# Decay rows of the state-space heads: from 64 mask products to one-hot fp32r products on running sums

## The chip, the cores and the metric

The kernel runs on one core of a Trainium2 chip. The metric is the device time of one execution in microseconds (us), as the median of repeated runs: 1359.59 us for the kernel before (three runs, 1359.41 to 1360.41). Five engines work side by side, each on its own list of instructions: TensorE (PE, its weight loads are shown as PEld), VectorE (DVE), ScalarE (ACT), GpSimd (POOL) and SyncE (SP, here only a queue of transfers). They wait for one another by semaphores.

## The reference

One layer of a hybrid trunk over 256 tokens of width 1024: an input projection, a state-space mixer (SSD, 16 heads) beside a gated recurrence (RG-LRU), an output projection, cross-attention into 256 memory tokens, and a mixture of experts (32 experts, 4 for each token), each behind an RMS norm. The part that matters here is the decay matrix of the SSD heads:

```
dt = softplus(dt_raw + ssd_dt_bias);  a = -exp(ssd_a_log)
a_cs = cumsum(dt * a)                       # running sums over the tokens, for each head
seg = a_cs[l] - a_cs[s];  decay = exp(where(s <= l, seg, -inf))
y_diag = (C_l . B_s) * decay @ (x * dt)
```

The kernel takes all 256 tokens as one piece, in two tiles of 128. For a head it needs, in each of the 128 partitions (the tokens s), the whole row of running sums a_cs[l] along the free axis; the partition's own a_cs[s] is then subtracted as a scalar by partition, and the difference goes through min(., 0), exp, and a product with the masked C.B.

## The kernel before, in words

All dense weights (44 chunks of 1024 x 256) come by SP into a ring of three slots. ACT writes a rounded copy of each half chunk (`w_hi`, L557), POOL the remainder (`w_lo`, L467), and PE multiplies with both (`split_product`, lines L808, L820, L834). `w_hi` and `w_lo` have three buffers, so ACT's copy of a half waits until PE has used an older half. ACT, DVE, POOL and PE each run one written-out order.

The order around the change, in time:

- POOL starts with constants (L414 to L437), some transfers that it issues (L443, L447), the tables `half_mask` and `hot` (L450 to L459; `hot` holds a 32 x 32 identity in each quarter of the partitions), and then the `w_lo` loop.
- At 83 us, after eight projected chunks, PE makes the bank `cumsum`: running sums with tokens on partitions (L882, mask `tri` as stationary operand) and the total of the first tile (L883). Then it transposes the normed memory (`norm_turn(1)`, L784, four banks of PSUM named `norm1_0` to `norm1_3`), and goes on to the products of the RG-LRU gates (L892, banks `lru0` to `lru7`). PSUM has four such banks, used in turn, so each waits for the release of the fourth before it: `norm1_3` for `cumsum`, `lru0` for `norm1_0`.
- DVE, when the bank `cumsum` is there, makes `seg_bias` from it (L1338 to L1343), and then the low halves of the transposed memory (`norm_turned(1)`, L1255). The first L1255 waits for L1343. ACT writes the high halves (L543). Each pair of L1255 releases one of the banks `norm1_0` to `norm1_3`.
- DVE then carries the long RG-LRU scan (L1351 to L1364) and eight convolutions (L1323, L1326) up to 195 us.
- From 196 us come the heads, two at a time, q = 0 to 7. `decay_rows(q)` on PE (L926) fills the bank `rowsq`; DVE's `exponents(q)` (L1389) reads it; ACT takes the exponential (L643, L655); DVE multiplies it by the masked C.B (L1414); PE forms the output (`ssd_heads`, L941); DVE finishes it (L1422 to L1426). PE's order in turn q is: the projection of one chunk for keys and values (L808 or L820), `decay_rows(q + 1)`, `ssd_heads(q)`. `decay_rows(0)` and four products C.B (L951, L952, banks `cb0` to `cb3`, read by DVE in L1404) stand ahead of the first turn. ACT's order has the copy of the next half chunk, which waits for PE, ahead of each exponential.

`decay_rows` before makes 32 products in all: for each head and tile, the column of `dtA` of that head, broadcast to 128 columns, is the stationary operand, and `tri` the moving one. Each fp32 product stands as two records in the trace, 64 together.

Of the kernel before, what the change touches and what calls it, by code (L numbers as in the profile page):

```python
# [5 lines left out]
F32 = mybir.dt.float32  # L6
F32R = mybir.dt.float32r
I32 = mybir.dt.int32
ALU = mybir.AluOpType
# [3 lines left out]
P = 128  # L13
BANK = 512
D = 1024
S = 256
T = S // P
KT = D // P
EPS = 1e-6
HEADS = 16  # L20
# [59 lines left out]
def hybrid_trunk_kernel(nc, x, mem, norm_mix, w_in, ssd_conv_w, ssd_conv_b, ssd_dt_bias, ssd_a_log, ssd_d,  # L80
# [3 lines left out]
    with ExitStack() as ctx:  # L84
        def sb(name, shape, dt=F32):
            return ctx.enter_context(nc.sbuf_tensor(name, shape, dt))

        def sem(name):
            return ctx.enter_context(nc.semaphore(name))
# [39 lines left out]
        dtA = sb("dtA", [P, T, HEADS])  # L129
# [19 lines left out]
        bias_rows = sb("bias_rows", [P, D], F32R)  # L149
        bias_pick = sb("bias_pick", [P, 2, P], F32R)  # L150
        half_mask = sb("half_mask", [P, P])
        hot = sb("hot", [P, EXPERTS + SPILLS + 2])

        tri = mask3[:, 0:P]
        ones = mask3[:, P:2 * P]
# [43 lines left out]
        def misc_bank(name):  # L199
            return misc[:, MISC_AT[name] % 4, :]  # L200
# [9 lines left out]
        bias_hi, bias_lo, bias_picked, hot_filled = (sem(n) for n in ("bias_hi", "bias_lo", "bias_picked", "hot_filled"))  # L210
# [6 lines left out]
        misc_filled = sem("misc_filled")  # L217
# [4 lines left out]
        dve_step = sem("dve_step")  # L222
        sp_step, sp_act = sem("sp_step"), sem("sp_act")
        dtA_made, seg_made, rate_made = sem("dtA_made"), sem("seg_made"), sem("rate_made")
        padded, pad_filled, tap_done, convolved = sem("padded"), sem("pad_filled"), sem("tap_done"), sem("convolved")
        wide_freed = sem("wide_freed")
        silu_made = sem("silu_made")
# [24 lines left out]
        def wait_misc_free(pe, name):  # L252

            n = MISC_AT[name] - 4
            if n >= 0:
                name, who = MISC_USES[n]
                pe.wait_ge(misc_freed[who], frees(who, name))
# [154 lines left out]
        def _(pool):  # L412
# [32 lines left out]
            for q in range(4):  # L445
                half = q // 2
                pool.dma_start(bias_raw[32 * q:32 * (q + 1), :], b_gate_up[0][:, half * D:(half + 1) * D])\  # L447
                    .then_inc(raw_landed, 16)

            pool.memset(half_mask[:, :], 0.0).then_inc(hot_filled, 1)  # L450
            pool.memset(hot[:, :], 0.0).then_inc(hot_filled, 1)
            pool.wait_ge(hot_filled, 2)
# [320 lines left out]
        def _(pe):  # L773
# [74 lines left out]
            bank = misc_bank("params")  # L848
# [7 lines left out]
            for s in range(WIDE):  # L856
                in_chunk(0, s)
                if s == 0:
# [3 lines left out]
                    for k in range(KT):  # L862
                        for n, (a, w) in enumerate(((aT_hi, w_dt_hi), (aT_lo, w_dt_hi), (aT_hi, w_dt_lo))):
                            last = pe.matmul(misc_bank("dtT")[0:HEADS, 0:S], w[:, k, :], a[:, k, :],
                                             start=(k == 0 and n == 0), stop=(k == KT - 1 and n == 2))
# [14 lines left out]
            bank = misc_bank("cumsum")  # L880
            for t in range(T):
                pe.matmul(bank[:, t * HEADS:(t + 1) * HEADS], tri, dtA[:, t, :], start=True, stop=True)  # L882
            pe.matmul(bank[:, 2 * HEADS:3 * HEADS], ones, dtA[:, 0, :], start=True, stop=True).then_inc(misc_filled, 1)  # L883
            norm_turn(1)

            pe.wait_ge(gates_landed, 64)
# [1 line left out]
            for j in range(KT):  # L888
                wait_misc_free(pe, f"lru{j}")
                bank = misc_bank(f"lru{j}")  # L890
# [28 lines left out]
            def decay_rows(q):  # L919

                name = f"rows{q}"
                wait_misc_free(pe, name)
                for hh in range(2):
                    for t in range(T):
                        at = hh * S + t * P
                        last = pe.matmul(misc_bank(name)[:, at:at + P],  # L926
                                         dtA[:, t, 2 * q + hh:2 * q + hh + 1].broadcast_to([P, P]), tri,
                                         start=True, stop=True)
                last.then_inc(misc_filled, 1)

            def ssd_heads(q):
# [283 lines left out]
        def _(dve):  # L1215
# [121 lines left out]
            bank = misc_bank("cumsum")  # L1337
            dve.tensor_copy(seg_bias[:, 1, :], bank[:, 2 * HEADS:3 * HEADS]).then_inc(dve_step, 1)  # L1338
            steps[0] += 1
            dve.tensor_scalar(seg_bias[:, 0, :], bank[:, 0:HEADS], -1.0, None, ALU.mult)  # L1340
            dve.tensor_scalar(seg_bias[:, 2, :], bank[:, HEADS:2 * HEADS], -1.0, None, ALU.mult).then_inc(misc_freed["dve"], 1)
            dve.wait_ge(misc_freed["dve"], frees("dve", "cumsum"))
# [344 lines left out]
```

## Time and profile before

| | |
|---|---|
| median of three runs | 1359.59 us |
| the profiled execution's own time | 1360.36 us |
| its span, first to last instruction | 1358.6 us |
| around the span | 1.76 us |
| TensorE's mean granted clock | 0.98 of full speed |
| busy: PE, DVE, ACT, POOL | 89%, 29%, 18%, 17% |
| SSD heads (q = 0 to 7), from the trace | 196 to 263 us |
| experts, from the trace | from 403 us on |

Times are read from the trace of that execution, in us from the span's start. The timeline gives start and duration of an instruction, or of several of one line that follow each other (x count); behind it in brackets stands the engine's idle time ahead of it and what ended that. The chain of waits follows the work that ended last back to the start, each step to what released it; what is not in it had time to spare.

### The profile page before, as it was taken

The numbers are of one execution on the slowest core, as the hardware profiler recorded it, in microseconds if no ns is written. First come the engines' busy times: TensorE is split into PE (matmuls) and PEld (weight loads), VectorE is DVE, ScalarE is ACT, GpSimd is POOL, SyncE is SP. The second block draws the span as 40 slices with busy tenths as digits, with TensorE's granted clock in tenths as the row PEclk, the third lists the DMA queues.
The fourth block names the chain that finished last, engine by engine and source line by source line (L and its number), as shares of the span: only waits on it lengthen the run. The fifth ranks groups of instructions, "written<-read, shape, count | busy, mean of one in ns | idle before, by whom it ended". The sixth has DMA issues, their size and how long they took to land.

```text
span 1358.6 us, 16804 instructions
## 1 busy us (share of the span) xinstructions
PE 1204.8 (89%) x6542; PEld 650.2 (48%) x6542; DVE 396.9 (29%) x728; ACT 243.3 (18%) x371; POOL 236.2 (17%) x126
## 2 busy tenths in 40 slices
PE   5979769998989999999988988898998889898896
PEld 5978768898973343333423233232323233232323
DVE  2838997552341221111211011021111112111102
ACT  4466243345430000000000000000000000000001
POOL 6648655485420000000000000000000000000000
PEclk9989889998989998999999999999999999999999
DMA  7434433344698999999999999999999999999996
GB/s 222 155 94 153 126 123 98 122 158 151 223 361 333 385 413 419 417 416 420 414 423 414 420 416 417 418 415 422 414 422 414 419 418 416 420 415 422 414 420 239
DMA packets 121031, 454.55 MB, mean 335 GB/s; under 512 B 8728, under 2 KB 53984, under 8 KB 88224
## 3 DMA queue, kind: packets, MB, share of 16 engines
q1 hardware_dynamic: 118592, 451.01, 83.6%
q0 software_dynamic: 656, 1.85, 0.6%
q10 hardware_dynamic: 1744, 1.14, 0.3%
q8 instruction: 28, 0.46, 0.2%
q14 instruction: 11, 0.09, 0.0%
HBM read 452.92 MB, written 1.05 MB: 334 GB/s over the span
## 4 chain that ended last, share of the span: by engine, by line
PE 44%; DMA 20%; SPq 18%; DVE 13%; issue 3%; ACT 2%; POOL 1%; DVEq 0%; POOLq 0%; ACTq 0%
SPq L353 17%; PE misc L1107 16%; DMA ring<-in_w_down_dram 14%; PE misc L1160 8%; DMA ring<-in_w_gate_up_dram 6%; PE wide L834 5%; DVE xbc L1326 5%; PE wide L808 4%; PE misc L1079 2%; PE wide L1086 2%; DVE kT L1362 2%; DVE scratch L1414 1%; PE misc L1095 1%; PE wide L820 1%; DVE scratch L1595 1%
## 5 line engine op out<-in xcount | busy, mean ns | idle before, releaser
L1107 PE MATMUL misc<-ring,scratch 128*64 128x512 f32 x1984 | 452.5, 600 | 30.7 <-DMA ring<-in_w_gate_up_dram 29.9
L1107 PEld LDWEIGHTS misc<-ring,scratch 128*64 128x64 f32 x1984 | 131.6, 137 | 333.6 <-issue 229.3
L1160 PE MATMUL misc<-ring,scratch 128*64 128x512 f32 x1024 | 228.3, 595 | 28.0 <-DMA ring<-in_w_down_dram 17.0
L467 POOL TENSOR_TENSOR w_lo<-ring,w_hi 128x1024 fp32r<-128x1024 f32 x88 | 223.1, 2555 | 139.5 <-ACT w_hi L557 139.2
L1578 DVE TENSOR_SCALAR scratch<-misc 128x512 f32<-128x512 f32 x32 | 22.1, 692 | 519.1 <-PE misc L1107 519.1
L1160 PEld LDWEIGHTS misc<-ring,scratch 128*64 128x64 f32 x1024 | 74.8, 137 | 171.2 <-issue 156.4
L557 ACT ACTIVATE w_hi<-ring 128x1024 fp32r<-128x1024 f32 x88 | 92.2, 1054 | 110.3 <-PE wide L808 55.5
L808 PE MATMUL wide<-aT_hi,w_hi 128*128 128x256 f32 x384 | 82.9, 299 | 18.3 <-ACT w_hi L557 17.5
L808 PE MATMUL wide<-aT_lo,w_hi 128*128 128x256 f32 x384 | 81.4, 295 | 0.0
L1079 PE MATMUL misc<-scratch,xn 128*128 128x128 f32 x544 | 67.1, 283 | 12.7 <-DVE scratch L1579 10.4
L1595 DVE COPY scratch<-misc 128x512 f32<-128x512 f32 x16 | 11.1, 692 | 223.4 <-PE misc L1160 223.4
L808 PEld LDWEIGHTS wide<-aT_hi,w_hi 128*128 128x128 f32 x384 | 63.9, 204 | 20.5 <-issue 15.6
L1079 PEld LDWEIGHTS misc<-scratch,xn 128*128 128x128 f32 x544 | 64.0, 197 | 16.5 <-issue 14.8
L1326 DVE SCALAR_TENSOR_TENSOR xbc<-scratch,par,xbc 128x256 f32<-128x256 f32 x72 | 65.0, 944 | 1.3
L808 PEld LDWEIGHTS wide<-aT_lo,w_hi 128*128 128x128 f32 x384 | 64.1, 205 | 0.0
L808 PE MATMUL wide<-aT_hi,w_lo 128*128 128x256 f32 x384 | 56.5, 292 | 7.7 <-POOL w_lo L467 7.7
L740 ACT ACTIVATE scratch<-scratch 128x512 f32<-128x512 f32 x16 | 10.1, 632 | 294.7 <-DVE scratch L1578 294.7
L742 ACT ACTIVATE scratch<-misc 128x512 f32<-128x512 f32 x16 | 9.6, 597 | 294.3 <-PE misc L1123 294.3
L1086 PE MATMUL wide<-scratch 128*128 128x512 f32 x128 | 59.2, 605 | 1.5 <-DVE scratch L1595 1.5
L808 PEld LDWEIGHTS wide<-aT_hi,w_lo 128*128 128x128 f32 x384 | 51.6, 199 | 9.4 <-POOL w_lo L467 9.4
L752 ACT ACTIVATE scratch<-misc 128x512 f32<-128x512 f32 x16 | 9.6, 597 | 247.0 <-PE misc L1160 247.0
L1086 PEld LDWEIGHTS wide<-scratch 128*128 128x128 f32 x128 | 23.0, 189 | 37.5 <-issue 35.1
(285 smaller groups left out, 1027.8 us busy)
## 6 DMA issues: line engine op xcount, KB each, us to landing
ring<-in_w_gate_up_dram SPq DMA_DIRECT2D x248, 1024.0 KB, 20.8
ring<-in_w_down_dram SPq DMA_DIRECT2D x128, 1024.0 KB, 18.8
ring<-in_w_in_dram SPq DMA_DIRECT2D x20, 1024.0 KB, 5.3
ring<-in_w_kv_dram SPq DMA_DIRECT2D x8, 1024.0 KB, 5.3
ring<-in_w_out_dram SPq DMA_DIRECT2D x8, 1024.0 KB, 5.0
ring<-in_w_q_dram SPq DMA_DIRECT2D x4, 1024.0 KB, 5.0
ring<-in_w_o_dram SPq DMA_DIRECT2D x4, 1024.0 KB, 5.0
xbc<-in_w_gate_up_dram SPq DMA_DIRECT2D x4, 1024.0 KB, 13.0
```

The source lines that it names most:

```text
L353: sp_.dma_start(dst, src).then_inc(landed, 16)
L467: pool.tensor_tensor(w_lo[:, n % UNITS, :, :], slot_view(slot)[:, KH * half:KH * (half + 1), :], w_hi[:, n % UNITS, :, :], ALU.subtract).t ...
L557: act.activation(w_hi[:, u % UNITS, :, :], slot_view(c % DENSE_RING)[:, KH * half:KH * (half + 1), :], ACT.Copy)\
L808: last = pe.matmul(wide[:, c % WIDE, j * S:(j + 1) * S], w[:, j * P:(j + 1) * P], acts[:, k, :], start=(first and k == 0 and j == 0), stop ...
L834: last = pe.matmul(wide[:, 2 * t + n // 2, at:at + CHUNK_COLS], acts[:, k, t * P:(t + 1) * P], w, start=(first_half and n % 2 == 0 and fir ...
L1079: last = pe.matmul(pair_ps[1][:, k * P:(k + 1) * P], xn[:, t, k * P:(k + 1) * P], pick[:, t, :], start=(t == 0), stop=(t == T - 1))
L1086: last = pe.matmul(wide[:, 2 * t + half, :], put[:, t * P:(t + 1) * P], y_sb[:, half * BANK:(half + 1) * BANK], start=False, stop=False, s ...
L1107: last = pe.matmul(ps[SLOTS * half:SLOTS * (half + 1), n * BANK:(n + 1) * BANK], xsel[:, k, SLOTS * b:SLOTS * (b + 1)], weights(p, chunk)[ ...
L1160: last = pe.matmul(pair_ps[0][SLOTS * b:SLOTS * (b + 1), n * BANK:(n + 1) * BANK], actT[:, b, f % 4, SLOTS * (f // 4):SLOTS * (f // 4 + 1) ...
L1326: last = dve.scalar_tensor_tensor(out=o, in0=src, scalar=par[:, col:col + 1], in1=o, op0=ALU.mult, op1=ALU.add)
L1362: last = dve.tensor_tensor_scan(rb[:, j, :], ab[:, j, :], ib[:, j, :], 0.0, ALU.mult, ALU.add)
L1595: dve.tensor_copy(y_sb[:, BANK:2 * BANK], pair_ps[0][:, BANK:2 * BANK]).then_inc(y_made["dve"], 1)
```

## The change

The bank `cumsum` gets a second form of the running sums, with heads on partitions: four fp32 products with the columns of `dtA` as stationary operand (16 heads) and `tri` as the moving one, twice over, at partitions 0 and 32. DVE writes them as fp32r into `sums_split`: the rounded sums in rows 0 to 15, and the sums minus their rounded form in rows 32 to 47. All other rows are cleared once by POOL. `hot_heads` is an fp32r copy of the first 16 columns of `hot`, which have ones at partition h and at partition 32 + h for head h (and at 64 + h and 96 + h, where `sums_split` is zero). `decay_rows(q)` then makes two fp32r products of 256 columns, 16 in all: the one-hot column of a head, broadcast to 128 columns, adds the two parts of that head's row into every partition. The running sums of both tiles are kept apart, as before.

```diff
+        sums_split = sb("sums_split", [P, S], F32R)
+        hot_heads = sb("hot_heads", [P, HEADS], F32R)
...
+            pool.memset(sums_split[:, :].bitcast(F32), 0.0).then_inc(sums_cleared, 1)
             pool.memset(half_mask[:, :], 0.0).then_inc(hot_filled, 1)
...
-            pe.matmul(bank[:, 2 * HEADS:3 * HEADS], ones, dtA[:, 0, :], start=True, stop=True).then_inc(misc_filled, 1)
+            pe.matmul(bank[:, 2 * HEADS:3 * HEADS], ones, dtA[:, 0, :], start=True, stop=True)
+            for at in (0, 32):
+                for t in range(T):
+                    last = pe.matmul(bank[at:at + HEADS, S + t * P:S + (t + 1) * P], dtA[:, t, :], tri,
+                                     start=True, stop=True)
+            last.then_inc(misc_filled, 1)
             norm_turn(1)
...
                 name = f"rows{q}"
                 wait_misc_free(pe, name)
+                pe.wait_ge(sums_made, 3)
                 for hh in range(2):
-                    for t in range(T):
-                        at = hh * S + t * P
-                        last = pe.matmul(misc_bank(name)[:, at:at + P],
-                                         dtA[:, t, 2 * q + hh:2 * q + hh + 1].broadcast_to([P, P]), tri,
-                                         start=True, stop=True)
+                    last = pe.matmul(misc_bank(name)[:, hh * S:(hh + 1) * S],
+                                     hot_heads[:, 2 * q + hh:2 * q + hh + 1].broadcast_to([P, P]), sums_split[:, :],
+                                     start=True, stop=True)
                 last.then_inc(misc_filled, 1)
...
             dve.tensor_copy(seg_bias[:, 1, :], bank[:, 2 * HEADS:3 * HEADS]).then_inc(dve_step, 1)
             steps[0] += 1
+            dve.wait_ge(sums_cleared, 1)
+            dve.wait_ge(hot_filled, 8)
+            dve.tensor_copy(hot_heads[:, :], hot[:, 0:HEADS]).then_inc(sums_made, 1)
+            dve.tensor_copy(sums_split[0:HEADS, :], bank[0:HEADS, S:2 * S]).then_inc(sums_made, 1)
+            dve.tensor_copy(sums_split[32:32 + HEADS, :], bank[32:32 + HEADS, S:2 * S]).then_inc(sums_hi, 1)
+            dve.wait_ge(sums_hi, 1)
+            dve.tensor_tensor(sums_split[32:32 + HEADS, :], bank[32:32 + HEADS, S:2 * S], sums_split[32:32 + HEADS, :],
+                              ALU.subtract).then_inc(sums_made, 1)
```

On DVE, at the bank `cumsum` (83 us), these instructions stand in a row before; the numbers behind L are lines of the kernel before, `misc` is the PSUM bank:

```order
L1238 TENSOR_SCALAR ring<-ring,stats 128x1024 [waits rstd_made]
L1338 COPY seg_bias<-misc 128x16 [waits misc_filled]
L1340 TENSOR_SCALAR seg_bias<-misc 128x16
L1341 TENSOR_SCALAR seg_bias<-misc 128x16
L1343 TENSOR_TENSOR seg_bias<-seg_bias 128x16 [waits misc_freed_dve]
L1255 SCALAR_TENSOR_TENSOR mT_lo<-misc,par,mT_hi 128x256 [waits norm_hi,seg_made]
L1255 SCALAR_TENSOR_TENSOR mT_lo<-misc,par,mT_hi 128x256
```

And on DVE at the same place in the changed kernel, with its own line numbers (L1346 was L1338, L1359 was L1343, L1263 was L1255):

```order
L1246 TENSOR_SCALAR ring<-ring,stats 128x1024 [waits rstd_made]
L1346 COPY seg_bias<-misc 128x16 [waits misc_filled]
L1350 CAST hot_heads<-hot 128x16 [waits hot_filled,sums_cleared]
L1351 CAST sums_split<-misc 16x256
L1352 CAST sums_split<-misc 16x256
L1354 TENSOR_TENSOR sums_split<-misc,sums_split 16x256 [waits sums_hi]
L1356 TENSOR_SCALAR seg_bias<-misc 128x16
L1357 TENSOR_SCALAR seg_bias<-misc 128x16
L1359 TENSOR_TENSOR seg_bias<-seg_bias 128x16 [waits misc_freed_dve]
L1263 SCALAR_TENSOR_TENSOR mT_lo<-misc,par,mT_hi 128x256 [waits norm_hi,seg_made]
L1263 SCALAR_TENSOR_TENSOR mT_lo<-misc,par,mT_hi 128x256
```

Four instructions now stand between the first read of the bank and the two that release it, and so ahead of `norm_turned(1)`.

On PE, at the first decay rows (196 us), before; `ring` is x * dt of the heads, `scratch` the finished decay matrix:

```order
L926 MATMUL misc<-mask,dtA 128x128 [waits misc_freed_dve]
L926 MATMUL misc<-mask,dtA 128x128 x3
L951 MATMUL misc<-xbc 128x256 [waits misc_freed_dve,silu_made]
L952 MATMUL misc<-xbc 128x128
L951 MATMUL misc<-xbc 128x256 [waits misc_freed_dve]
L952 MATMUL misc<-xbc 128x128
L951 MATMUL misc<-xbc 128x256 [waits misc_freed_dve]
L952 MATMUL misc<-xbc 128x128
L951 MATMUL misc<-xbc 128x256 [waits misc_freed_dve]
L952 MATMUL misc<-xbc 128x128
L926 MATMUL misc<-mask,dtA 128x128 [waits misc_freed_dve]
L926 MATMUL misc<-mask,dtA 128x128 x3
```

And on PE in the changed kernel, at the bank `cumsum` (its L886 was L882, L788 was L784), and, behind the dots, one of the eight groups of decay rows (L934 was L926):

```order
L886 MATMUL misc<-dtA,mask 128x16 [waits dtA_made,misc_freed_dve]
L886 MATMUL misc<-dtA,mask 128x16
L887 MATMUL misc<-dtA,mask 128x16
L890 MATMUL misc<-mask,dtA 16x128 x4
L788 MATMUL misc<-ident,ring 128x128 [waits misc_freed_dve,normed_dve,normed_act]
L788 MATMUL misc<-ident,ring 128x128 x3
...
L934 MATMUL misc<-sums_split,hot_heads 128x256 [waits sums_made,misc_freed_dve]
L934 MATMUL misc<-sums_split,hot_heads 128x256
```

Each group of four products has become two, with a wait for `sums_made` added, and four products have been added at the bank `cumsum` ahead of the transposes of the memory.

## Rows read from the trace of the kernel before

**Rows 1.** Page, busy times and DMA share in 40 slices.
```profile
PE 1204.8 (89%) x6542; PEld 650.2 (48%) x6542; DVE 396.9 (29%) x728; ACT 243.3 (18%) x371; POOL 236.2 (17%) x126
...
DMA  7434433344698999999999999999999999999996
```

**Rows 2.** Chain of waits, one turn of the heads: start us, us, what.
```profile
211.60 0.87 PE misc L941 x8
212.47 3.08 PE wide L808 x24
...
216.54 0.84 ACT scratch L655
217.40 2.53 DVE scratch L1414
```

**Rows 3.** Timeline, the same turn on POOL, PE and DVE.
```profile
216.71 2.39 POOL L467 TENSOR_TENSOR w_lo<-ring,w_hi 128x1024 fp32r<-128x1024 f32 x1 [3.02 <-ACT w_hi L557]
...
218.25 1.05 PE L926 MATMUL misc<-mask,dtA 128*128 128x128 f32 x8
219.84 1.63 DVE L1389 TENSOR_SCALAR scratch<-misc,seg_bias 128x128 f32<-128x128 f32 x6
220.06 0.87 PE L941 MATMUL misc<-scratch,ring 128*64 128x256 f32 x8 [0.76 <-DVE scratch L1414]
```

**Rows 4.** Timeline, the first decay rows, DVE and PE.
```profile
195.22 2.48 DVE L1374 TENSOR_TENSOR ring<-misc,dt 128x512 f32<-128x512 f32 x4
195.96 2.08 PE L926 MATMUL misc<-mask,dtA 128*128 128x128 f32 x8 [6.86 <-DVE ring L1374]
198.08 1.64 DVE L1389 TENSOR_SCALAR scratch<-misc,seg_bias 128x128 f32<-128x128 f32 x6 [0.38 <-PE misc L926]
199.82 2.17 DVE L1404 TENSOR_TENSOR scratch<-misc,mask 128x384 f32<-128x384 f32 x4
```

**Rows 5.** Chain of waits from the bank cumsum to the scan.
```profile
85.99 0.89 DVE mT_lo L1255 x2
87.01 7.14 PE misc L892 x32
...
107.00 2.82 DVE xn L1355
```

**Rows 6.** Timeline at the bank cumsum, DVE, then POOL.
```profile
84.19 0.18 DVE L1338 COPY seg_bias<-misc 128x16 f32<-128x16 f32 x1 [9.94 <-PE misc L883]
84.28 0.17 DVE L1340 TENSOR_SCALAR seg_bias<-misc 128x16 f32<-128x16 f32 x1
...
84.56 1.08 DVE L1343 TENSOR_TENSOR seg_bias<-seg_bias 128x16 f32<-128x16 f32 x1
...
85.55 2.37 POOL L467 TENSOR_TENSOR w_lo<-ring,w_hi 128x1024 fp32r<-128x1024 f32 x1
```

**Rows 7.** Groups by line: L1079, then line L1274 (ns min/median/max).
```profile
L1079 PE MATMUL misc<-scratch,xn 128*128 128x128 f32 x544 | 67.1, 283 | 12.7 <-DVE scratch L1579 10.4
...
L1274 DVE COPY dtT<-misc x1: 413/413/413, 29.9 to 29.9; 16x256 f32<-16x256 f32 x1
```

**Rows 8.** Chain of waits at the start, then a POOL memset from the timeline.
```profile
16.79 0.21 POOL half_mask L450
...
21.54 5.60 PE wide L808 x32
...
0.94 0.42 POOL L415 MEMSET mask<- 128x384 f32 x1
```

**Rows 9.** Two stretches (third figure from the end: PEclk), then PE's timeline after two gaps.
```profile
22.80:24.20 1.40, 1.40 (x9) 1.40 (x9) 0.00 (x0) 0.84 (x1) 1.40 (x2) 0.50 0.00 0
84.00:88.00 4.00, 2.94 (x23) 2.62 (x23) 3.43 (x10) 4.00 (x10) 3.92 (x2) 1.00 0.68 204
...
21.54 1.78 PE L808 MATMUL wide<-aT_hi,w_lo 128*128 128x256 f32 x8 [2.62 <-POOL w_lo L467]
...
87.01 7.14 PE L892 MATMUL misc<-xbc,scratch 128*128 128x256 f32 x32 [1.06 <-DVE mT_lo L1255]
```

More of the change, by code:

```diff
@@ L224, in hybrid_trunk_kernel @@
         dtA_made, seg_made, rate_made = sem("dtA_made"), sem("seg_made"), sem("rate_made")
+        sums_cleared, sums_hi, sums_made = sem("sums_cleared"), sem("sums_hi"), sem("sums_made")
         padded, pad_filled, tap_done, convolved = sem("padded"), sem("pad_filled"), sem("tap_done"), sem("convolved")
```

## The prediction

> **What bounds the kernel now.** I read the page first: PE is busy for 89% of the span, but the DMA engines are full only from the fourteenth of 40 slices on [rows 1]. The change lies in the serial part ahead of that, so the busy shares say nothing about it; the chain of waits does, read in the three places that the change touches, and the timeline shows what lies beside it.
>
> In the turns of the heads the chain goes round as L941 on PE, half a projection on PE, ACT's copy of the next half chunk, ACT's exponential, DVE's product L1414, and L941 again: from 211.60 to 220.06, 8.46 us for a turn [rows 2, 3]. The decay rows are not in it. In the timeline they run at 218.25 for 1.05 us, behind the second half of the projection, and PE then stands idle for 0.76 us until L1414 is done [rows 3]. The reader of the rows, L1389, starts at 219.84, since DVE is in L1414 until 219.93 (217.40 + 2.53), 0.5 us after the rows were ready at 219.3 [rows 2, 3]. So neither PE nor DVE waits for them.
>
> At the first decay rows it is different: DVE stands 0.38 us idle for L926 [rows 4].
>
> At the bank `cumsum` the chain goes through DVE: two L1255 from 85.99, then PE's gate products L892 from 87.01, then on through ACT and PE to the DVE passes ahead of the scan at 107.00 [rows 5]. What delays L1255 delays all of this.
>
> **The change part by part.**
>
> *The turns, q = 1 to 7.* Removed: 8 records in 1.05 us, 0.13 us each [rows 3]. Added: two fp32r products of 256 columns; the projection's are of that kind and run at 3.08 / 24 = 0.128 us [rows 2], so 0.26 us. PE saves 0.79 us a turn, 5.5 us in seven turns, and all of it is added to PE's wait for L1414. I take 0. What hides it is the projection's first half, ACT and L1414 in series; were that cover gone, the 5.5 us would be won. Were the new products at fp32's price (L892: 7.14 / 32 = 0.22 us a record [rows 5], four records, 0.89 us), they would still be under 1.05 us, so no loss either.
>
> *The first decay rows.* 8 records in 2.08 us, 0.26 us each, since PE comes from a gap of 6.86 us at half the speed that it has later [rows 4]. New: 2 x 2 x 0.128 = 0.51 us, so the rows are ready 1.6 us earlier, at 196.5. DVE is in L1374 until 195.22 + 2.48 = 197.70 and can start L1389 then instead of at 198.08: 0.38 us. L1404 follows; its four take 2.17 / 4 = 0.54 us each and the last would read its bank at 201.1, when the C.B products, moved up by up to 1.6 us from about 201.4, are there. I take -0.4 us; bounds -0.4 (DVE is full then) and 0 (if PE, started earlier, gets its full clock later).
>
> *POOL at the start.* One memset of 128 x 256 stands ahead of `half_mask`, which is in the chain at 16.79, and the chain goes on to PE's products at 21.54 [rows 8]. A memset of 128 x 128 costs 0.21 us there, one of 128 x 384 takes 0.42 us [rows 8]; I take 0.3 us, between them, bounds 0.2 and 0.42. Nothing hides it: PE waits 2.62 us for that POOL list [rows 9].
>
> *The bank cumsum.* PE gets four fp32 products of 128 columns, two records each as L926 had: 8 x 67.1 / 544 = 8 x 0.123 = 0.98 us [rows 7]; if their 16 stationary columns make them cheaper, perhaps half. I take 0.98, as all rows of this width are alike. DVE's first read thus moves from 84.19 to 85.17. On DVE come a cast of 128 x 16 (0.1 us, as L1338 to L1340 start 84.19 and 84.28 [rows 6]), two casts of 16 x 256 out of PSUM (0.41 us each, by L1274 [rows 7]), and a subtraction with one operand in PSUM (0.45 us, as an L1255: 0.89 for two [rows 5]): 1.37 us. L1343 then comes up at 84.56 + 0.98 + 1.37 = 86.91 instead of 84.56.
>
> Here lies the point on which the size turns. L1343 took 1.08 us, and L1338 of the same 128 x 16 took 0.18 [rows 6]. It ended at 85.64, just as one L467 on POOL ended and the next began, at 85.55, which runs to 87.92 [rows 6]. The row reads as: DVE was held until POOL's instruction was over. At 86.91 L1343 would meet the next one and be held to about 88.0, in place of 85.64. L1255 had waited for ACT as well, until 85.99 [rows 5], so it moves by 2.0 us, and L892 with it.
> The Trainium skill ("SBUF — State Buffer", section "Who interferes with whom") says that a VectorE instruction with two SBUF inputs shares a port with a GpSimd instruction that reads SBUF, and that the second to issue blocks fully until the first ends. L1343 has two such inputs, and its 1.08 us in place of 0.18 agree. By the rule this part costs 2.0 us; without it L1343 would be done at 87.1 and the part would cost 1.1.
>
> I take +2.0, the held case, since L1343's own row shows it. The bounds are 0.6 (PE's records at half price, no hold) and 2.3 (the casts' and POOL's place 0.3 us later). Hidden behind it: the transposes of the memory, which PE starts 1.0 us later (without that cover up to 1.0 us of their own), and the later release of the bank, which `norm1_3` waits for, with ACT's last two L543 and all L892 queued behind it; DVE is later than these.
>
> *Waits added.* `sums_made` on PE, ahead of each group of decay rows: filled at about 87 us, needed at 196; the C.B products and `ssd_heads` are queued behind it and never see it. `hot_filled` and `sums_cleared` on DVE: POOL has both done ahead of the product that frees PE at 21.54 [rows 9]. No cost; the bounds are 0 on both sides, with 60 us and more between.
>
> *Sum.* 0 - 0.4 + 0.3 + 2.0 = +1.9 us. After 107 us I find nothing that takes it back: the chain goes on through DVE, and DMA fills up only later [rows 1, 5]. The profiled execution took 1360.36 us (span 1358.6 and 1.76 around it), which makes 1362.3; it is 0.77 above the median of the three runs, so for a median I forecast 1359.59 + 1.9 = **1361.5 us**.
>
> **The rivals.**
>
> *A. The decay rows count in each turn.* For it: PE is busy in most of a turn, and 64 records go. Against it: the chain without L926, and the 0.76 us of idle PE [rows 2, 3]. It would give 1.9 - 5.5 = -3.6, 1356.0 us: faster. Decisive point: whether L1414 ends earlier once the rows do.
>
> *B. DVE isn't held.* L1343 slips in, or POOL's instructions lie otherwise, and L1255 starts at 86.91 + 0.18 = 87.1, 1.1 us later than before. For it: their place against DVE is a matter of 1 us. Against: they start from ACT work that the change leaves alone. -0.4 + 0.3 + 1.1 = +1.0, 1360.6 us.
>
> *C. PE's clock falls at the bank cumsum.* PE idled 1.06 us ahead of L892 and kept its full granted clock, 1.00; after 2.62 us of idling ahead of 21.54 the clock was 0.50, the lower level, 1.2 GHz, in 22.80 to 24.20 [rows 9]. The change makes two gaps there, about 0.3 and 1.5 us with a short run of transposes between. If that is enough, L892 starts at half speed. The price is that of the start: 32 L808 took 5.60 us [rows 8] in place of 32 x 0.128 = 4.1 [rows 2], 1.5 us. Sum +3.4, 1363.0 us: slower. It decides if L892 starts at the lower level; the new gaps lie between the one that kept the clock and the one that lost it.
> The Trainium skill ("TensorE: Matmul & The Clock Gate", Part 1) says that the throttled state is the default and that activity releases it; both gaps agree, and by it any longer idle time of PE is a risk. The turns of the heads, where PE's wait grows from 0.76 to 1.55 us, are exposed to it too, but PE is busy for most of each turn.
>
> *D. Nothing of it is on the path*, neither loss nor gain: 1359.6 us. Against it: L1255 and the memsets in the chain [rows 5, 8].
>
> **How the numbers follow.** Forecast 0.58 (its own range 1360.3 to 1362.6), A 0.10, B 0.13, C 0.14, D 0.05. A measurement of this kernel can tell about 0.2%, 2.7 us, from no change: below 1356.9 is faster, above 1362.3 slower. Faster: A, 0.10. Slower: C, and 0.08 of the forecast's own upper end, 0.22. Within: 0.68. For 8 in 10 the range leaves out A and the upper half of C: 1358.0 to 1363.5.
>
> **What the profile will show.** If right: turns of the heads still 8.46 us long, with PE's wait ahead of L941 near 1.5 us in place of 0.76; the group of two decay products at about 0.4 us with its tail; L1343's counterpart near 1.0 us long or more, ending where a POOL instruction does; L892 about 2.2 us later than before, with all that follows; the first `w_lo` 0.3 us later. Wrong would be: a shorter turn (A), L1343 at 0.2 us (B), a granted clock of 0.50 in the 4 us behind the transposes (C), or a gain further on that takes the 1.9 us back, which these rows do not show.

## The result, and the profile after

The changed kernel takes 1363.88 us (median of 10 runs, 1362.13 to 1364.21); the kernel before, beside it on the same chip, 1359.78 us (10 runs, 1358.26 to 1360.60). The ratio is 1.0028, with a 95% interval of 1.0019 to 1.0038: slower by 4.1 us, where +1.9 us had been forecast. The range ended at 1363.5.

| | before | after |
|---|---|---|
| median beside each other | 1359.78 us | 1363.88 us |
| the profiled execution's own time | 1360.36 us | 1362.17 us |
| its span | 1358.6 us | 1359.9 us |
| mean granted clock | 0.980 | 0.982 |
| first decay rows begin | 195.96 us | 198.42 us |
| last group of L941 (now L949) begins | 262.39 us | 265.53 us |

The page after answers to [rows 1]: busy times, and the DMA share in 40 slices.

```profile
PE 1200.0 (88%) x6502; PEld 643.9 (47%) x6502; DVE 399.0 (29%) x732; ACT 244.5 (18%) x371; POOL 236.6 (17%) x127
...
DMA  7424433344597999999999999999999999999996
```

PE is busy for 4.8 us less and has 40 records fewer (64 - 16 = 48 fewer in the decay rows, 8 more at the bank `cumsum`), and the time is longer. This is what a share of busy time can't tell.

**The start**, chain of waits of after (start us, us, what), beside [rows 8]:

```profile
16.69 0.32 POOL sums_split L453
17.01 0.14 POOL half_mask L454
...
19.37 2.34 POOL w_lo L471
21.75 4.09 PE wide L812 x32
```

The memset costs 0.32 us, and the first `w_lo` begins at 19.37 in place of 19.16. But the 32 products behind it took 4.09 us in this execution and 5.60 in that of before [rows 8]. In the other kernels run for this case, whose work on PE is the same here, they took 4.1, 5.4 to 5.6, or 6.8. So two single profiles can differ by 2.7 us ahead of anything that the change touches on PE. Here both ends favour after: it gains 1.5 us at the start, and 2.0 us in 96 products at 324.75 (11.75 us, before 13.78 at 321.09), which is why the two profiled executions lie only 1.8 us apart. The profiled execution of after is also one of the two shortest of its ten, and the other eight took 1363.52 to 1364.21 us, so its rows show one case and not the middle one. Times below are therefore taken from the start of PE's stretch ahead of a place, and the verdicts from medians.

**The bank cumsum**, timeline of after on POOL, DVE and PE (start us, us, engine, line, operation, idle time before it in brackets), beside [rows 5, 6]. L1346 was L1338, L1359 was L1343, L1263 was L1255, L901 was L892:

```profile
77.28 9.40 POOL L471 TENSOR_TENSOR w_lo<-ring,w_hi 128x1024 fp32r<-128x1024 f32 x4 [0.48 <-ACT w_hi L561]
...
82.56 0.62 PE L890 MATMUL misc<-mask,dtA 128*16 128x128 f32 x8
...
83.24 0.17 DVE L1346 COPY seg_bias<-misc 128x16 f32<-128x16 f32 x1 [10.23 <-PE misc L890]
83.33 1.07 DVE L1350 CAST hot_heads<-hot 128x16 fp32r<-128x16 f32 x1
...
84.31 0.41 DVE L1351 CAST sums_split<-misc 16x256 fp32r<-16x256 f32 x1
...
85.20 0.42 DVE L1354 TENSOR_TENSOR sums_split<-misc,sums_split 16x256 fp32r<-16x256 f32 x1
...
85.94 0.77 DVE L1359 TENSOR_TENSOR seg_bias<-seg_bias 128x16 f32<-128x16 f32 x1
...
85.96 0.66 PE L788 MATMUL misc<-ident,ring 128*128 128x128 f32 x4 [1.31 <-DVE seg_bias L1357]
...
87.77 8.83 PE L901 MATMUL misc<-xbc,scratch 128*128 128x256 f32 x32 [1.15 <-DVE mT_lo L1263]
```

POOL's four instructions take 2.35 us each, so the last three of them end at 81.98, 84.33 and 86.68. The cast of `hot_heads`, 128 x 16 and forecast at 0.1 us, ends (at 84.40) with the second of these, and L1359 (at 86.71) with the third. PE's last products of the projection start at 74.49, and the first L1263 (at 86.74) lies 12.25 us behind that; before it was 85.99 - 75.73 = 10.26. That is +2.0 us. Then come the 32 gate products: 8.83 us in place of 7.14 [rows 5]. Their first stretch by window, with PE busy throughout and the granted clock third from the end:

```profile
87.77:92.00 4.23, 4.23 (x12) 3.44 (x13) 2.20 (x6) 2.70 (x5) 0.00 (x0) 0.60 0.33 117
```

0.60 over this stretch is mostly the lower level, 1.2 GHz, as in the stretch at 0.50 of [rows 9]. PE had idled for 1.31 and 1.15 us ahead of it, where before there was one gap of 1.06 us and a clock of 1.00.

**The first decay rows**, timeline on DVE and PE, a window, and then the chain, all of after, beside [rows 4]. L934 was L926, L1405 was L1389, L1430 was L1414:

```profile
197.68 2.48 DVE L1390 TENSOR_TENSOR ring<-misc,dt 128x512 f32<-128x512 f32 x4
...
198.42 0.79 PE L934 MATMUL misc<-sums_split,hot_heads 128*128 128x256 f32 x2 [6.85 <-DVE ring L1390]
...
200.07 1.63 DVE L1405 TENSOR_SCALAR scratch<-misc,seg_bias 128x128 f32<-128x128 f32 x6
```
```profile
199.00:204.50 5.50, 5.50 (x19) 4.71 (x18) 4.34 (x12) 5.18 (x6) 4.68 (x2) 0.51 0.23 64
```
```profile
200.72 0.85 PE misc L959 x2
...
203.28 0.85 PE misc L959 x2
...
205.15 0.97 DVE scratch L1430
```

The rows take 0.79 us in place of 2.08, and L1405 starts 2.39 us behind L1390 in place of 2.86: the gain that was forecast is there on DVE. But all four C.B pairs ran at a granted clock of 0.51 (0.85 us for a 256-column pair), where before the second took 0.55 us and the last two, at full clock, 0.43. So L1430 starts 7.47 us behind L1390; before, 202.03 - 195.22 = 6.81. In place of -0.4 us the place costs +0.7 in this execution.

**A turn**, chain of after, and PE's two rows of it from the timeline, beside [rows 2, 3]:

```profile
214.70 0.87 PE misc L949 x8
215.57 3.09 PE wide L812 x24
...
219.64 0.84 ACT scratch L659
...
220.50 2.53 DVE scratch L1430
...
223.17 0.87 PE misc L949 x8
```
```profile
212.89 0.40 PE L934 MATMUL misc<-sums_split,hot_heads 128*128 128x256 f32 x2
...
214.70 0.87 PE L949 MATMUL misc<-scratch,ring 128*64 128x256 f32 x8 [1.41 <-DVE scratch L1430]
```

8.47 us, as before. The decay rows take 0.40 us in place of 1.05, and PE's wait has grown from 0.76 to 1.41 us: what PE saves it waits.

### The profile page after: what moved, and what is told of

It reads as the page before. It is cut to its first block, busy times and chain, and to the rows that moved or that the text cites. A ratio compares the mean times of both kernels' runs of the same rounds, so it can differ in the third digit from the quotient of the medians.

```text
span 1359.9 us, 16738 instructions
## 1 busy us (share of the span) xinstructions
PE 1200.0 (88%) x6502; PEld 643.9 (47%) x6502; DVE 399.0 (29%) x732; ACT 244.5 (18%) x371; POOL 236.6 (17%) x127
## 3 DMA queue, kind: packets, MB, share of 16 engines
HBM read 452.92 MB, written 1.05 MB: 334 GB/s over the span
## 4 chain that ended last, share of the span: by engine, by line
PE 41%; SPq 23%; DMA 17%; DVE 13%; issue 3%; ACT 2%; POOL 1%; DVEq 0%; POOLq 0%; ACTq 0%
SPq L356 22%; DMA ring<-in_w_down_dram 17%; PE misc L1115 16%; PE misc L1168 7%; PE wide L838 5%; DVE xbc L1334 5%; PE wide L812 4%; DVE kT L1378 2%; PE misc L1087 2%; DVE scratch L1430 1%; PE misc L1103 1%; PE wide L1094 1%; PE wide L824 1%; DVE scratch L1611 1%; PE misc L901 1%
## 5 line engine op out<-in xcount | busy, mean ns | idle before, releaser
L812 PE MATMUL wide<-aT_hi,w_hi 128*128 128x256 f32 x384 | 81.5, 295 | 18.8 <-ACT w_hi L561 18.2
L812 PE MATMUL wide<-aT_lo,w_hi 128*128 128x256 f32 x384 | 79.9, 291 | 0.0
L812 PEld LDWEIGHTS wide<-aT_hi,w_hi 128*128 128x128 f32 x384 | 62.5, 200 | 20.9 <-issue 15.2
L812 PEld LDWEIGHTS wide<-aT_lo,w_hi 128*128 128x128 f32 x384 | 62.6, 200 | 0.0
L812 PE MATMUL wide<-aT_hi,w_lo 128*128 128x256 f32 x384 | 54.8, 285 | 7.4 <-POOL w_lo L471 7.4
L812 PEld LDWEIGHTS wide<-aT_hi,w_lo 128*128 128x128 f32 x384 | 49.6, 192 | 9.3 <-POOL w_lo L471 9.3
```

What stands on the lines that cost most here:

```text
L812: last = pe.matmul(wide[:, c % WIDE, j * S:(j + 1) * S], w[:, j * P:(j + 1) * P], acts[:, k, :], start=(first and k == 0 and j == 0), stop ...
```

## The experiments

Two questions were open: why the loss is larger than +1.9, and whether the saving in the turns is really hidden and not absent. The theories that the expectations name: **P**, the loss comes from the preparation (the memset, DVE's detour, and the clock at the gate products); **D**, the new products or their waits slow the heads; **G**, the gate products are long for another reason than PE's gaps; **S**, the detour is a plain sum of DVE's instructions, with no hold by POOL; **H**, the turn's saving is hidden by ACT's order; **Q**, the turn is set by ACT's copies and POOL instead; **L**, the short rows delay the return of PE's clock at the first heads; **F**, the clock's return varies whatever PE does there. Ratios are to the kernel before, run beside each. Diffs are against the changed kernel unless another is named.

### The sums alone, decay rows as before

```diff
-                pe.wait_ge(sums_made, 3)
                 for hh in range(2):
-                    last = pe.matmul(misc_bank(name)[:, hh * S:(hh + 1) * S], hot_heads[...], sums_split[:, :], ...)
+                    for t in range(T):
+                        at = hh * S + t * P
+                        last = pe.matmul(misc_bank(name)[:, at:at + P], dtA[...], tri, ...)
```

> The running sums are made as in the changed kernel, but the decay rows come from the old 32 fp32 products; the sums are not used. Theory P (the loss lies in the preparation: POOL's memset 0.2 us, DVE's detour at the bank cumsum 2.0 us, and a fall of PE's clock behind it that costs the gate products 1.7 us): slower than before by 3 to 5 us, as the changed kernel is (+4.1), with the gate products taking near 8.8 us in place of 7.1. Rival D (the new products or their wait slow the heads): within 1 us of before.

Measured: 1365.25 us, ratio 1.0045 [1.0032, 1.0059], 5.6 us over before and so a little over the 3 to 5 that P expected. Without the new rows and their wait all of the loss is still there: it comes with the preparation, and D falls. Its trace repeats that of after at the bank `cumsum`: gaps of 1.38 and 1.15 us, gate products of 8.83 us, clock 0.60 behind them. The first group of rows takes 2.08 us again and L1431 starts 0.46 us later than its counterpart in after. The 1.4 us between the two medians is within what their intervals leave open.

### PE's gaps filled

```diff
+                    if n == 1 and b >= 2:
+                        pe.wait_ge(wide_freed, 1)
+                        for _ in range(4):
+                            pe.matmul(wide[:, 0, 0:P], ident[:, :], ident[:, :], start=True, stop=True)
```

> The changed kernel with four idle fp32 products of 128 columns behind the third and behind the fourth bank of the memory's transposes (about 1 us each, into a bank that nobody reads), so that PE hardly idles ahead of the gate products. Theory P: the gate products take 7.1 us again in place of 8.8 and the kernel is 1.7 us faster than the changed one (about 2.4 us slower than before). Rival G (the gate products are longer for another reason, such as waits for ACT's release of the banks): they stay at 8.5 us or more, and the time at +4.

Measured: 1362.87 us, ratio 1.0026 [1.0016, 1.0035]. Timeline on PE, then the window behind the gaps:

```profile
84.62 1.06 PE L794 MATMUL wide<-ident 128*128 128x128 f32 x8
...
85.97 0.66 PE L788 MATMUL misc<-ident,ring 128*128 128x128 f32 x4 [0.29 <-DVE seg_bias L1361]
...
86.47 1.06 PE L794 MATMUL wide<-ident 128*128 128x128 f32 x8
```
```profile
87.78:92.00 4.22, 4.22 (x20) 3.73 (x21) 2.20 (x6) 4.04 (x9) 0.00 (x0) 1.00 0.35 119
```

PE starts its stretch at 74.51 as in after (74.49) and reaches the gate products at 87.78 (87.77), with gaps of 0.29 and 0.26 us in place of 1.31 and 1.15. The clock stays at 1.00 and the 32 products take 7.14 us. With everything ahead of them equal, the gaps are what cost 1.69 us in the profile of after, and G falls. The median moves by only 1.0 us, and the two intervals overlap, so over all executions this gain is not shown to differ from zero. A reason is seen in three later kernels, which all start this stretch near 77.1: they have two gaps there, of 0.55 and 1.15, 0.34 and 1.37, and 2.59 and 0.34 us, and yet run the gate products in 7.14 us. The first of them has the very code of after up to this place (the kernel with 24 idle products ahead of the heads, below); the third has more idle time than after. Chain of that first one, at the start and at the gate products:

```profile
21.70 6.75 PE wide L812 x32
...
90.35 7.14 PE misc L901 x32
```

So the gaps can cost this and don't always. These three had paid elsewhere: their first 32 products ran for 6.75 to 6.80 us, where after, the sums alone and the filled gaps have 4.09 to 4.10 and before 5.60. With the same code the gate products end at 97.49 here and at 96.60 in after, against 94.15 before. That the place at which the clock is lost differs from execution to execution is read from these six profiles; how often each case comes in the timed runs of the changed kernel leaves no record.

### The cast of hot_heads moved out of the way

```diff
+            dve.wait_ge(sums_cleared, 1)
+            dve.wait_ge(hot_filled, 8)
+            dve.tensor_copy(hot_heads[:, :], hot[:, 0:HEADS]).then_inc(sums_made, 1)
             wait_misc_filled(dve, "cumsum")
```

> The changed kernel with the cast of hot_heads moved on DVE ahead of the wait for the bank cumsum, where DVE idles. In the changed kernel that cast takes 1.07 us. Theory P, with DVE held by POOL: the last operation on seg_bias comes up 1 us earlier and is held 1 us longer, until the same POOL instruction ends, so the first low half of the memory starts within 0.2 us of the same place and the kernel takes the same, +4 us against before. Rival S (the detour is the plain sum of DVE's instructions): 1.0 us faster than the changed kernel.

Measured: 1363.33 us, ratio 1.0028 [1.0019, 1.0037]: as the changed kernel. The chain, and POOL's timeline:

```profile
88.33 1.00 DVE seg_bias L1359
89.36 0.89 DVE mT_lo L1263 x2
```
```profile
79.90 9.38 POOL L471 TENSOR_TENSOR w_lo<-ring,w_hi 128x1024 fp32r<-128x1024 f32 x4 [0.48 <-ACT w_hi L561]
```

The cast itself now stands where POOL has been idle for some microseconds (its next instruction starts at 77.05, behind 7.94 us of idling), and there it takes 0.17 us:

```profile
75.55 0.17 DVE L1346 CAST hot_heads<-hot 128x16 fp32r<-128x16 f32 x1
```

So the 1.07 us in after are not its own size but the hold. They are gone from the bank `cumsum` here, and L1263 still lies 12.24 us behind PE's start at 77.12. L1359 ends at 89.33 and POOL's instruction at 89.28: what came up earlier on DVE waited for the same end. A plain sum (S) has no place for this. As a test against S this place is weak, since PE ran the stretch ahead 0.75 us slower here (8.31 us in place of 7.56), which uses up most of what the cast had taken.

### The bias made first

```diff
+            dve.tensor_scalar(seg_bias[:, 0, :], bank[:, 0:HEADS], -1.0, None, ALU.mult)
+            step(dve.tensor_scalar(seg_bias[:, 2, :], bank[:, HEADS:2 * HEADS], -1.0, None, ALU.mult))
+            dve.tensor_tensor(seg_bias[:, 1, :], seg_bias[:, 1, :], seg_bias[:, 0, :], ALU.add).then_inc(seg_made, 1)
             dve.tensor_copy(sums_split[0:HEADS, :], bank[0:HEADS, S:2 * S]).then_inc(sums_made, 1)
```

> As the version with the early cast of hot_heads, but DVE makes seg_bias first out of the bank cumsum, and only then the two casts and the subtraction. Theory P, with DVE held by POOL: the last operation on seg_bias comes up 1.2 us earlier and is done at the end of the POOL instruction before, the rest needs no port that POOL holds, and the first low half of the memory starts 0.7 to 1.0 us earlier against PE's first product of that stretch (11.3 to 11.6 us behind it in place of 12.24). Rival S (the sum of DVE's instructions): the same place, 12.2 us, as the same instructions run.

Measured: 1362.75 us, ratio 1.0022 [1.0009, 1.0034], not told apart from the changed kernel. Timeline on DVE, then on POOL:

```profile
87.04 2.34 DVE L1354 TENSOR_TENSOR seg_bias<-seg_bias 128x16 f32<-128x16 f32 x1
```
```profile
84.66 4.69 POOL L471 TENSOR_TENSOR w_lo<-ring,w_hi 128x1024 fp32r<-128x1024 f32 x2
```

POOL's two instructions meet at 87.00. The 128 x 16 sum came up at 87.04, 0.04 us behind the start of the second, and stood for 2.34 us until that ended. The first L1264 came 13.47 us behind PE's start; both expectations are missed, by more than a microsecond, and to the wrong side of both. It is the clearest row on the hold: an instruction of the size of those beside it, which read PSUM and take 0.16 us, pays for a whole one on POOL, and which one it meets is decided by less than 0.1 us. These are the rows of one execution of 1366.38 us, and the eleven lie between 1359.12 and 1366.52; whether the sum slipped in ahead of POOL's instruction in others, no trace shows.

### The sums made later, in a bank of their own

```diff
+              + [("sums", "dve")]
...
+                if s == 0:
+                    wait_misc_free(pe, "sums")
+                    ... the four products, into the bank "sums"
...
+            wait_misc_filled(dve, "sums")
+            ... the two casts and the subtraction, ahead of the scan
```

The cast of `hot_heads` stands ahead of the bank `cumsum`, and the memset ahead of POOL's first transfers.

> The changed kernel with the preparation moved to where the engines wait anyway: the running sums by head get a bank of their own, made by PE behind the first projected chunk after the gate products (near 100 us) and split by DVE ahead of the scan, where it idles 9 us; the cast of hot_heads stands ahead of the wait for the bank cumsum, the memset ahead of POOL's first transfers. Theory P: the bank cumsum goes as before (gate products 7.1 us, starting near 87.0), and the time is that of before, -1 to +0.5 us. Rival D: the heads still lose, +1.5 us or more.

Measured: 1360.39 us, ratio 1.0003 [0.9992, 1.0014]: no difference to the kernel before. Chain:

```profile
84.44 1.39 DVE seg_bias L1359
85.86 0.89 DVE mT_lo L1268 x2
86.75 0.14 issue
86.89 7.14 PE misc L897 x32
```

L1268 lies 9.96 us behind PE's start at 75.90 (10.26 before, 12.25 after), and the gate products take 7.14 us. Three parts of the preparation put elsewhere take back 3.5 of 4.1 us. P holds. The run moves all three at once, so it doesn't divide the 3.5 us among them.

### ACT's exponential ahead of its copy, on the kernel before

```diff
-                leave(KV0 + q, dst, ACT.Copy, wide_freed)
-                if q + 1 < 8:
+                def exponential():
...
+                leave(KV0 + q, dst, ACT.Copy, wide_freed, exponential if q + 1 < 8 else None)
```

Inside `leave` the exponential now stands ahead of the copy of the next half chunk. This edit is against the kernel before.

> The kernel before, with one change in ACT's order: in each turn of the heads the exponential stands ahead of the copy of the next half chunk, not behind it. Theory H (the decay rows are hidden because ACT's copy waits for PE's half projection, and L1414 and the exponential come behind it): the turn loses its wait and is bound by PE's own work, 8.46 - 0.76 = 7.7 us, so 5 us faster than before. Rival Q (the turn is bound by the projection's weights, that is by ACT's copies and POOL): the turn stays at 8.4 us or grows, within 1 us of before or slower.

Measured: 1353.33 us, ratio 0.9954 [0.9939, 0.9968]. Chain of a turn:

```profile
209.44 0.89 PE misc L929 x8
210.33 0.80 PE misc L944 x8
211.13 5.95 PE wide L811 x48
```

The turn is 7.64 us, PE never waits in it, and the decay rows (L929) are in the chain. Its DVE product, counterpart of L1414, stands at 207.64 with 0.95 us in place of 2.53: it comes up 0.10 us ahead of a POOL instruction (207.74) and not in the midst of one. In after it comes up at 212.04, POOL's `w_lo` runs from 211.35 to 213.74, and the product ends 0.8 us behind that. So, by these rows, 1.6 us of the 8.46 us of a turn were the same hold as at the bank `cumsum`. The new order takes away both this and ACT's wait for PE's half projection, and no run parts the two.

### The same order with the new rows

The edits of the two runs above together.

> The version with the late preparation (its own bank near 100 us) and the exponential ahead of ACT's copy. Theory H: PE bounds the turn, and the decay rows now count: 8.46 - 0.76 - 0.79 = 6.9 us a turn, 10 to 11 us faster than the same version without the reordering, 9 to 11 us faster than before, and 5 us faster than the kernel before with the same reordering. Rival Q: no more than 5 us faster than before, the same as with the old decay rows.

Measured: 1351.12 us, ratio 0.9932 [0.9917, 0.9946]. Chain of a turn:

```profile
210.34 0.23 PE misc L942 x2
210.58 0.80 PE misc L957 x8
211.38 5.94 PE wide L816 x48
```

6.97 us: what the new rows save in a turn (0.89 - 0.23 = 0.66 us) now shortens it from 7.64. H holds for the turn and Q falls. The time is 8.5 us under the kernel before, a little short of the 9 to 11 expected, and 2.2 us under the kernel with ACT's order alone, where 5 were expected. The same kernel was run a second time:

> The version with the late preparation and the exponential ahead of ACT's copy once more, beside the padded one on the same chip: 8 to 10 us faster than before, turns of 6.97 us.

Measured: 1350.78 us, ratio 0.9937 [0.9924, 0.9951]. The difference to the kernel with ACT's order alone is 2.2 to 2.6 us in the medians, where seven turns would give 4.7; from the first decay rows to the last output group, the profile of the second run gives 55.24 us in place of 59.70, which is 4.5, and that of the first 56.56, or 3.1, with the clock's return at the first heads between them. Why the medians show only about half of it stays open.

### The clock at the first heads

Three runs asked what delays the return of PE's clock there. First, 24 idle products ahead of the first rows of the changed kernel:

```diff
+            pe.wait_ge(pad_filled, 12)
+            for _ in range(24):
+                pe.matmul(wide[:, 3, 0:P], ident[:, :], ident[:, :], start=True, stop=True)
             decay_rows(0)
```

> The changed kernel with 24 idle fp32 products of 128 columns on PE between the transposes of x and the first decay rows (about 6 us of the 7 in which PE idles there, into a bank that nobody reads). Theory P with the clock: the first decay rows and the C.B products run at the full clock, 0.22 and 0.44 us for a pair in place of 0.43 and 0.85, the last one is ready 2.5 us earlier, and DVE's product L1414 comes 1.1 us earlier, so the kernel is 1 us faster than the changed one (+3 against before). Rival: the C.B products wait for DVE's release of the banks, and nothing moves.

Measured: 1366.34 us, ratio 1.004 [1.0026, 1.0054]; the gain of 1 us on the changed kernel that was expected didn't come. The chain behind the C.B products, and a window:

```profile
206.00 1.55 PE misc L949 x8
207.55 5.10 PE wide L812 x24
```
```profile
205.30:212.10 6.80, 6.10 (x29) 5.47 (x30) 5.78 (x12) 0.67 (x2) 0.00 (x0) 0.50 0.33 112
```

The C.B products did run at full clock, and L949 came 7.42 us behind the start of DVE's L1393 (198.58) in place of 8.57. But then the clock fell to 0.50 for 6.8 us, in a stretch that has 1.00 in after, and L949 with L812 took 6.65 us in place of 3.94. In this execution, of 1366.94 us, the loss was moved, not removed; the seven lie between 1361.35 and 1366.98 us, and the others left no trace.

The same 24 products on the fastest version:

> The late preparation, the exponential ahead of ACT's copy, and the 24 idle products ahead of the heads. Theory H with P: 1 us faster than the version without the idle products, 10 to 12 us faster than before. Rival Q: no more than 6 us faster than before.

Measured: 1351.79 us, ratio 0.9947 [0.9933, 0.9962]: no gain there either.

Last, three idle products behind `decay_rows(0)` of that version, to make the short rows as long as the old ones:

> The version with the late preparation and the exponential ahead of ACT's copy, with three idle fp32 products of 128 columns (six records) between the first decay rows and the C.B products, so that PE is at work as long there as with the old decay rows. In the profiles of that version and of the kernel before with the same reordering PE starts there at the same time (195.6 us) and its clock had last fallen at the same time, but the clock came back at 202.1 with the new rows and at 198.8 with the old ones. Theory L (the short rows and the waits behind them leave PE with less to do, so its clock comes back later): the clock comes back near 199, the C.B products end near 201 in place of 201.8, and the first L941 starts 0.5 to 1 us earlier; 0.5 to 1 us faster in all. Rival F (the time at which the clock comes back varies from execution to execution whatever PE does): the clock comes back near 202, and the C.B products end 1.5 us later, near 203.

Measured: 1350.63 us, ratio 0.9934 [0.9921, 0.9948], against 1350.78 without them in the same comparison. L falls: padding changes nothing. The profiles say so too. The time from PE's first product at the heads to full clock was 3.4 us with old rows before, 5.8 in the run with sums alone, which has old rows as well, 3.2 with ACT's order alone; with new rows 5.9 in after, 6.4 and 3.2 in two runs of one and the same kernel, and 3.7 with padding. The repeat shows the early case in its timeline on PE, the C.B pair at half its time from the third on:

```profile
198.20 1.06 PE L967 MATMUL misc<-xbc 128*128 128x256 f32 x2
...
199.40 0.60 PE L967 MATMUL misc<-xbc 128*128 128x256 f32 x2
```

F holds in its main claim: neither the form of the rows nor their length sets it. The times that it named (the clock back near 202, the C.B products done near 203) were missed too, with 200.3 and 202.2 in this profile. What does set it stays open.

## Why the prediction was wrong

The direction was right and the size was not: +4.1 us with an interval of 2.6 to 5.2, against +1.9 and a range up to 1363.5.

- **The turns**, 0: right. 8.47 us, PE's wait 1.41 us for a forecast near 1.5. The cover that the prediction named (half a projection, ACT and L1414 in series) is the one that the run with ACT's order changed took away, and the saving appeared. The whole saving had been worked out as 0.79 us a turn; 0.65 to 0.67 was measured. Rival A, that the rows count already, fell.
- **The memset**, +0.3: right, 0.32 us.
- **The bank cumsum**, +2.0: right in size, 2.0 us from PE's start, but by terms two of which missed, in opposite directions. PE's eight records cost 0.59 us in the chain and not 0.98: the case of cheap stationary columns, which had been given as the bound. The cast of `hot_heads` cost 1.07 and not 0.1, because POOL held it too. The other three were as forecast, 0.41, 0.42 and 0.42 with their spacing. L1359 was held, ending at POOL's end, so rival B fell; 0.77 us long and not 1.08, since it came up later in POOL's instruction.
 The Trainium skill ("SBUF — State Buffer", section "Who interferes with whom") names `copy` and `cast` beside the instruction with two SBUF inputs as operations that can take the shared port. The 1.07 us of a 128 x 16 cast, ending with POOL's instruction, agree, and so do its 0.17 us where POOL was idle; the prediction had applied the rule to L1343 alone, and taken the cast's price from L1338, which reads PSUM.
- **The clock at the gate products**, 0: here is the step that failed. The sum has no term for PE's clock behind the two gaps. The prediction had the mechanism as rival C, 1.5 us on top of the forecast, and gave it a chance of 0.14. The fall came, at 1.69 us in two profiles, and with the gaps filled it was gone. The first gap was mis-sized as well, 1.31 us for a forecast of 0.3 (the second was 1.15 for 1.5), since the cast of `hot_heads` stood ahead of the release of the bank. And the reading under the term, that 1.06 us of idling kept the clock and 2.62 lost it [rows 9], doesn't hold as a rule for the length of a gap: 2.59 us kept it in one profile, while 1.31 and 1.15 lost it. So part of the 1.5 us belonged into the sum. Since the fall doesn't come in every execution, its share in the median is between 0 and 1.7; the medians with and without filled gaps differ by 1.0, within their intervals.
- **The first decay rows**, -0.4: wrong sign. The gain on DVE came, but the four C.B pairs behind ran at the lower level and L1430 stood 0.66 us later than before. The bound of 0, "if PE, started earlier, gets its full clock later", was the right thought with too tight an end: what PE has ahead of it at the lower level is six products more (three C.B pairs), not only the rows. It isn't the form of the rows that does this: the run with the sums alone has it with the old rows, and two runs of one and the same kernel differ in it. DVE did get its 0.4 us; that this would reach the chain was wrong.
- **The waits added**, 0: right, none of them is in the chain; the run without the new rows and their waits is no faster.

By these terms +0.3 + 2.0 + 0 to 1.7 for the clock at the gates + 0 to 0.7 at the heads is +2.3 to +4.7; measured +4.1. By medians the parts fit: taking the preparation out of the way gives back 3.5 us, and 0.6 stays. The 2.3 us of memset and detour stand in the rows of after; that the rest is the clock is argued from the profiles. How it divides among the gate products, the heads and the first 32 products (6.75 to 6.80 us in three profiles of kernels with this preparation, 5.60 before) can't be told from single profiles, and stays open.

## What to carry to other kernels

A saving on an engine that waits in each round is worth nothing until the order that makes it wait is changed; here the swap of two ACT instructions was worth 6 us alone, and made the rows' saving count. Preparation that moves onto the path ahead of a long PE stretch can cost twice: the detour itself, and the gaps that it opens in PE, which can drop the clock for what follows; so put it where the path has slack, as the late sums did. And where a short DVE instruction with its operands in SBUF stands beside long POOL instructions, price it by POOL's next end and not by its size.

## What the runs showed of the hardware

- A DVE sum of 128 x 16 took 0.77, 1.00, 1.39 and 2.34 us, and a cast of 128 x 16 between SBUF tiles 0.30 to 1.12 us in the chains, by where they fell in POOL's instructions of 2.35 us: each ended within 0.1 us of the end of one. The same cast with POOL idle took 0.17 us.
- A product of 16 stationary columns with 128 fp32 columns took 0.62 / 8 = 0.08 us a record, where one of 128 stationary columns takes 0.123 [rows 7]. Two fp32r products of 256 columns took 0.23 us in the chain at full clock.
- Two gaps of PE, 1.31 and 1.15 us in one profile and 1.38 and 1.15 in another, were followed by the lower clock for some 4 us, while 2.59 and 0.34 us in a third were not. After about 7 us of idling the return to full clock took 3.2 to 6.4 us, in the same kernel. In one profile, idle products that kept the clock up over one place were followed by 6.8 us at 0.50 right behind.
